# Four weight sums of each gate and up pair: from VectorE to accumulating transfers of GpSimd

**Profile.** The page is one execution under the profiler, slowest core; times in us unless marked ns, Lnnn a source line. Parts: engine busy times, 40 slices in busy tenths (PEclk is TensorE's granted clock), DMA queues, the critical chain, the costliest instruction groups (busy, mean ns, idle before and its releaser), DMA issues.

```text
span 1638.4 us, 23808 instructions
## 1 busy us (share of the span) xinstructions
PE 1601.1 (98%) x9444; PEld 1552.1 (95%) x9444; DVE 1046.5 (64%) x1620; ACT 662.5 (40%) x1068; POOL 81.1 (5%) x50
## 2 busy tenths in 40 slices
PE   6999899999999999999999999999999999999998
PEld 5999889989999999999999888798999999999998
DVE  5433665776776577477654666678767747756764
ACT  4532224553343244144332666555424414423431
POOL 3000100000000000000122122000000000000000
PEclk9999999999999999999999999999999999999999
DMA  4121002121222122212222211031222221221222
GB/s 139 52 65 53 26 27 65 53 77 52 78 78 78 52 78 79 77 52 71 80 70 79 66 44 39 12 91 52 65 80 63 84 71 52 71 84 52 78 77 78
DMA packets 197294, 108.12 MB, mean 66 GB/s; under 512 B 5536, under 2 KB 195104, under 8 KB 197184
## 3 DMA queue, kind: packets, MB, share of 16 engines
q1 hardware_dynamic: 195520, 104.61, 22.7%
q0 software_dynamic: 288, 1.57, 0.3%
q10 hardware_dynamic: 1376, 0.42, 0.1%
HBM read 99.51 MB, written 3.15 MB: 63 GB/s over the span
## 4 chain that ended last, share of the span: by engine, by line
PE 92%; DVE 4%; ACT 1%; issue 1%; DMA 1%; ACTq 0%; DVEq 0%
PE unit_ps L574 15%; PE unit_ps L576 14%; PE unit_ps L575 14%; PE unit_ps L876 13%; PE unit_ps L878 13%; PE unit_ps L877 13%; PE unit_ps L1043 2%; PE misc_ps L1010 1%; PE misc_ps L574 1%; PE misc_ps L576 1%; PE misc_ps L575 1%; PE unit_ps L769 1%; DMA w_raw<-in_ab_w_in 1%; DVE w_lo L1492 1%; DVE negmax L1980 1%
## 5 line engine op out<-in xcount | busy, mean ns | idle before, releaser
L876 PE MATMUL unit_ps<-h_pair,w_hi 128*128 128x384 f32 x1232 | 413.4, 336 | 6.1 <-ACT t L1351 3.7
L878 PE MATMUL unit_ps<-h_pair,w_lo 128*128 128x384 f32 x1232 | 412.2, 335 | 0.0
L877 PE MATMUL unit_ps<-h_pair,w_hi 128*128 128x384 f32 x1232 | 412.2, 335 | 0.0
L574 PE MATMUL unit_ps<-pair_b,w_hi 128*128 128x384 f32 x960 | 323.2, 337 | 6.5 <-DVE w_lo L1492 5.1
L576 PE MATMUL unit_ps<-pair_b,w_lo 128*128 128x384 f32 x960 | 321.3, 335 | 0.0
L575 PE MATMUL unit_ps<-pair_b,w_hi 128*128 128x384 f32 x960 | 321.3, 335 | 0.0
L876 PEld LDWEIGHTS unit_ps<-h_pair,w_hi 128*128 128x128 f32 x1232 | 231.3, 188 | 8.8 <-ACT t L1351 5.0
L877 PEld LDWEIGHTS unit_ps<-h_pair,w_hi 128*128 128x128 f32 x1232 | 231.3, 188 | 0.0
L878 PEld LDWEIGHTS unit_ps<-h_pair,w_lo 128*128 128x128 f32 x1232 | 231.3, 188 | 0.0
L574 PEld LDWEIGHTS unit_ps<-pair_b,w_hi 128*128 128x128 f32 x960 | 180.3, 188 | 8.8 <-DVE w_lo L1492 6.3
L1128 ACT ACTIVATE w_hi<-w_raw 128x1024 fp32r<-128x1024 f32 (+3 forms) x83 | 78.7, 948 | 257.8 <-PE unit_ps L576 194.1
(11 more groups left out here) (255 smaller groups left out, 2061.4 us busy)
## 6 DMA issues: line engine op xcount, KB each, us to landing
w_raw<-in_w_gate SPq DMA_DIRECT2D x22, 512.0 KB, 4.0
w_raw<-in_w_up SPq DMA_DIRECT2D x22, 512.0 KB, 5.2
w_raw_more<-in_w_gate SPq DMA_DIRECT2D x22, 512.0 KB, 4.0
w_raw_more<-in_w_up SPq DMA_DIRECT2D x22, 512.0 KB, 5.2
w_raw<-in_w_down SPq DMA_DIRECT2D x24, 384.0 KB, 3.6
w_raw_more<-in_w_down SPq DMA_DIRECT2D x24, 384.0 KB, 3.5
w_raw<-in_ab_w_in SPq DMA_DIRECT2D x16, 512.0 KB, 4.0
w_raw<-in_c_w_in SPq DMA_DIRECT2D x12, 512.0 KB, 3.8
```

The source lines that it names most:

```text
L574: pe.matmul(out, w_hi, m_hi, start=start, stop=False)
L876: pe.matmul(out, hi, m_hi, start=starts and k == 0, stop=False, skip_group_check=True)
L877: pe.matmul(out, hi, m_lo, start=False, stop=False, skip_group_check=True)
L878: last = pe.matmul(out, lo, m_hi, start=False, stop=k == HK - 1, skip_group_check=True)
```

**Starting point.**

| | before |
|---|---|
| median of 3 runs | 1642.0 us |
| profiled execution, its time | 1640.27 us |
| its span | 1638.4 us |
| TensorE busy | 1601.1 us (98%) |
| VectorE busy | 1046.5 us (64%) |
| ScalarE busy | 662.5 us (40%) |
| GpSimd busy | 81.1 us (5%) |
| HBM read | 99.51 MB, 63 GB/s over the span |

**Task.**

```python
D_MODEL = 1024
FFN_HIDDEN = -(-8 * D_MODEL // (3 * 256)) * 256
...
def swiglu_ffn(x, norm_g, w_gate, w_up, w_down):
    h = rms_norm(x, norm_g)
    return x + (jax.nn.silu(h @ w_gate) * (h @ w_up)) @ w_down

def trunk(x, ab_norm, ab_w_in, gla_up_f, gla_bias_f, gla_up_b, gla_bias_b, gla_out_norm, ab_w_out,
          c_norm, c_w_in, c_q_norm, c_k_norm, c_w_out, ffn_norm, ffn_w_gate, ffn_w_up, ffn_w_down):
    for i in range(DEPTH):
        j = i // 2
        if i % 2 == 0:
            x = ab_mixer(x, ab_norm[j], ab_w_in[j], gla_up_f[j], gla_bias_f[j], gla_up_b[j], gla_bias_b[j],
                         gla_out_norm[j], ab_w_out[j])
        else:
            x = c_mixer(x, c_norm[j], c_w_in[j], c_q_norm[j], c_k_norm[j], c_w_out[j])
        x = swiglu_ffn(x, ffn_norm[i], ffn_w_gate[i], ffn_w_up[i], ffn_w_down[i])
    return x
```

**Change tried.** VectorE no longer makes the four sums. SyncE loads the upper half of the up weights a second time, 256 KB, straight into the sum buffer of the pair (the two buffers alternate by pair). GpSimd issues five transfers within the core's own memory (SBUF) per pair, each 128 x 512 float32 (256 KB), that add their source to their target. In this order: the lower half of up onto the sum buffer, the upper half of gate onto it, the upper half of up onto the upper half of gate in place, the lower half of up onto the upper half of up in place, and the lower half of gate onto the sum buffer. Each waits for the landing of the one whose result it uses, and for the low split that reads what it overwrites. The first two of the next pair are issued behind the last of this one. One more wait (`act_lo`) orders a VectorE write.

```diff
+PAIR_AT = [BASE[f"gate_up{_l}{_c}"] + PRODUCTS * _i for _l in range(2) for _c, _t in enumerate(CHUNKS) for _i in range(_t)]
...
         def product_source(n):
 
             (gate, _), (up, _) = RAW_AT[n]
-            return (raws[gate][:, 0:HK, :], raws[gate][:, HK:, :], wsum[1][:, :, :], raws[gate][:, 0:HK, :],
-                    wsum[0][:, :, :], raws[up][:, HK:, :], wsum[1][:, :, :])[PAIR_OF[n][1]]
+            q, j = PAIR_OF[n]
+            return (raws[gate][:, 0:HK, :], raws[gate][:, HK:, :], wsum[q % 2][:, :, :], raws[gate][:, 0:HK, :],
+                    raws[up][:, 0:HK, :], raws[up][:, HK:, :], wsum[q % 2][:, :, :])[j]
...
+            def first_sum(q, src):
...
+                if q >= 2:
+                    sp.wait_ge(lo_split, PAIR_AT[q - 2] + PRODUCTS - KT)
+                sp.dma_start(wsum[q % 2][:, :, :], src.rearrange("(k p) n -> p k n", p=P)).then_inc(sum_landed[q % 2], 16)
...
                         for mat in (w_gate, w_up):
                             weights(mat[layer][:, (first + i) * P:(first + i + 1) * P], KT)
+                        first_sum(FT * layer + first + i,
+                                  w_up[layer][0:HK * P, (first + i) * P:(first + i + 1) * P])
...
-                    act.wait_ge(sums_ready, 4 * q + {2: 2, 3: 3, 4: 1, 6: 4}[j])
+                    act.wait_ge({2: gate_added, 3: tops_added, 4: ups_added, 6: all_added}[j], 16 * (q + 1))
...
-            def weight_sums(n):
-
-                q, j = PAIR_OF[n]
-                (gate, _), (up, turn) = RAW_AT[n]
-                if j == 1:
-                    dve.wait_ge(weights_landed[up], 16 * turn)
-                    dve.tensor_tensor(wsum[0][:, :, :], raws[up][:, 0:HK, :], raws[up][:, HK:, :], ALU.add).then_inc(sums_ready, 1)
-                    dve.wait_ge(sums_ready, 4 * q + 1)
-                    dve.tensor_tensor(wsum[1][:, :, :], wsum[0][:, :, :], raws[gate][:, 0:HK, :], ALU.add).then_inc(sums_ready, 1)
-                elif j == 2:
-                    dve.wait_ge(sums_ready, 4 * q + 2)
-                    dve.tensor_tensor(raws[gate][:, 0:HK, :], raws[gate][:, 0:HK, :], raws[up][:, 0:HK, :], ALU.add).then_inc(
-                        sums_ready, 1)
-                elif j == 5:
-                    dve.wait_ge(sums_ready, 4 * q + 3)
-                    dve.wait_ge(lo_split, n - KT)
-                    dve.tensor_tensor(wsum[1][:, :, :], wsum[1][:, :, :], raws[gate][:, HK:, :], ALU.add).then_inc(sums_ready, 1)
...
+                        if q:
+                            dve.wait_ge(act_lo, q)
                         dve.wait_ge(p7_kept, q + 1)
...
+                def with_lower_up(q):
+                    up, turn = slots(q)[1]
+                    pool.wait_ge(weights_landed[up], 16 * turn)
+                    pool.wait_ge(sum_landed[q % 2], 16 * (q // 2 + 1))
+                    pool.dma_start(wsum[q % 2][:, :, :], raws[up][:, HK:, :], accum_op=ALU.add).then_inc(up_added, 16)
+
+                def with_upper_gate(q):
+                    gate, turn = slots(q)[0]
+                    pool.wait_ge(weights_landed[gate], 16 * turn)
+                    pool.wait_ge(up_added, 16 * (q + 1))
+                    pool.dma_start(wsum[q % 2][:, :, :], raws[gate][:, 0:HK, :], accum_op=ALU.add).then_inc(gate_added, 16)
+
+                def upper_parts(q):
+                    (gate, _), (up, _) = slots(q)
+                    pool.wait_ge(gate_added, 16 * (q + 1))
+                    pool.wait_ge(lo_split, PAIR_AT[q] - KT + 1)
+                    pool.dma_start(raws[gate][:, 0:HK, :], raws[up][:, 0:HK, :], accum_op=ALU.add).then_inc(tops_added, 16)
+
+                def up_parts(q):
+                    up, _ = slots(q)[1]
+                    pool.wait_ge(tops_added, 16 * (q + 1))
+                    pool.dma_start(raws[up][:, 0:HK, :], raws[up][:, HK:, :], accum_op=ALU.add).then_inc(ups_added, 16)
+
+                def all_parts(q):
+                    gate, _ = slots(q)[0]
+                    pool.wait_ge(lo_split, PAIR_AT[q] + 2 - KT + 1)
+                    pool.dma_start(wsum[q % 2][:, :, :], raws[gate][:, HK:, :], accum_op=ALU.add).then_inc(all_added, 16)
+
+                first, end = FT * layer, FT * (layer + 1)
+                with_lower_up(first)
+                with_upper_gate(first)
+                for q in range(first, end):
+                    upper_parts(q)
+                    up_parts(q)
+                    all_parts(q)
+                    if q + 1 < end:
+                        with_lower_up(q + 1)
+                        with_upper_gate(q + 1)
```

More of the change, by code:

```diff
@@ L399, in trunk_kernel @@
         h_squared = sem("h_squared")
-        sums_ready = sem("sums_ready")
+        sum_landed = [sem(f"sum_landed{j}") for j in range(2)]
+        up_added, gate_added, tops_added, ups_added, all_added = (sem("up_added"), sem("gate_added"), sem("tops_added"),
+                                                                  sem("ups_added"), sem("all_added"))
         h_full, n_ready, hp_hi, hp_lo = sem("h_full"), sem("n_ready"), sem("hp_hi"), sem("hp_lo")
@@ L508, in weights @@
                     weights_landed[slot], 16)
+            def first_sum(q, src):
+                if q == 0:
+                    sp.wait_ge(mixed_lo, HEADS + 2 * FG)
+                    sp.wait_ge(state_sum, 2 * NS)
+                elif q == FT:
+                    sp.wait_ge(qk_lo, len(QK))
+                    sp.wait_ge(pT_done, len(STEPS))
+                if q >= 2:
+                    sp.wait_ge(lo_split, PAIR_AT[q - 2] + PRODUCTS - KT)
+                sp.dma_start(wsum[q % 2][:, :, :], src.rearrange("(k p) n -> p k n", p=P)).then_inc(sum_landed[q % 2], 16)
             def turn_head(i):
@@ L1518, in ahead @@
                     split_lo(m)
-                    if m in PAIR_OF:
-                        weight_sums(m)
             def gain_lo(f, gain, pair, tile):
@@ L1819, in project @@
                 lo(3, f, nsum[:, 0, :])
-                weight_sums(PREP[n][0])
                 lo(4, f, nsum[:, 1, :])
                 split_lo(PREP[n][1])
-                weight_sums(PREP[n][1])
                 fourth(f)
@@ L2055, in _, with weight_sums, slots @@
             keys(3)
+            def weight_sums(layer):
+                def slots(q):
+                    return RAW_AT[PAIR_AT[q]]
+                def with_lower_up(q):
[31 more added lines that the diff above has]
+                        with_upper_gate(q + 1)
+            weight_sums(0)
             squares(2, CHAIN["ffn0"])
@@ L2076, in _ @@
                 pool.tensor_tensor(pair[:, 1, :], T[4][:, :], pair[:, 0, :].bitcast(F32), ALU.subtract).then_inc(qk_lo, 1)
+            weight_sums(1)
 def _tables():
```

**Outcome.** The kernel now needs 5.0% more time.

The changed kernel took 1723.5 us, the median of 4 runs (1722.11 to 1726.83), against 1642.05 us of the kernel before in the same runs: a ratio of 1.0497 (95% interval 1.0479 to 1.0514), 81 us slower. The forecast was 1660 us with a range of 1634 to 1730 us.

What follows compares the result with a forecast made beforehand. TensorE was taken to bound the feed-forward layers at 14.5 us per pair, with GpSimd's transfer chain slightly longer. Over eight chunks, 22 us of stalls less 4 us gained at the entries gave 1660 us, range 1634 to 1730 us.

Steps and rivals of the forecast that it cites:

- The direction: Whole kernel: the change makes it slower, chance 0.57, against 0.30 for faster and 0.13 for within 0.2%.
- The gain at the two entries: Where a layer enters its feed-forward part: VectorE's sums delay it about 3 us per entry; removing them gains 3 to 6 us.
- dangerous place: GpSimd's transfers per pair: 3 x 4.3 + 1.4 = 14.3 us against 14.5 us of TensorE, on the edge.
- head start: Lead of the transfer chain in each chunk of four to six pairs, about 5 us, so only later pairs stall.
- 22 us of stalls: TensorE's stalls over eight chunks, from a chain of 15.8 us per pair, 1.3 us over, after its head start.
- the stated limit: Transfers landing in under 4.2 us keep the chain hidden behind TensorE; only the entries' gain is left, 1637 us.
- The price of an addition alone: Landing of a 256 KB GpSimd transfer: 3.6 us scaled from 768 KB, 4.3 us with the target read as well.
- the 0.5 us for the loads: Extra time per landing with weight loads running beside the chain: 0.5 us, making the chain 15.8 us per pair.

**Why the prediction had the direction but not the size.**

The main cause of the 81 us is that an addition made by a transfer keeps the transfer engines busy for more than twice as long as a copy of the same bytes. With the five additions of a pair turned into plain copies, every wait and load left as it was, the kernel took 1639.8 us in place of 1723.5 us: 0.7 us of all 16 engines per transfer against 1.7 us. A pair's transfers form a loop, three landings in a row and two issues, and with the additions a turn of it took 16.8 us or more in most cases, where TensorE needs 14.5 us.

The extra time is in two of the three steps. In one step GpSimd waits for the third of three transfers issued within 1.1 us: it took 5.7 us with additions and 3.3 us with copies. Three times 1.7 us of all engines are 5.1 us, an estimate that nearly fills this step. The step after it took 4.7 to 5.4 us in most turns, where the copies landed in 2.6 us. The step of the upper parts, which has the weight loads beside it, took 5.3 us in many turns, but a plain copy in its place took 5.0 us or more as well: this length belongs to the loads.

What held. The direction was forecast with a chance of 0.57. TensorE bounds the feed-forward part at 14.5 us per pair (14.56 us measured between pairs), so lighter work on VectorE gains nothing there: with no sums at all the pairs were still 14.56 us apart. The gain at the two entries, said to be 3 to 6 us, exists: with no sums at all the kernel took 1634.7 us, 5 to 7 us less than before. The changed kernel did not get it: the VectorE instruction that starts once per pair started first at 338.4 us, against 337.8 us before. The prediction's dangerous place, a loop of three landings and two issues per pair, was the place of the loss.

The step that failed is the size of that loop: "With 0.5 us more per landing the chain takes 15.8 us, 1.3 us over. Its head start is about 5 us per chunk", from which 22 us of stalls came. Even by these terms the sum is lower: 1.3 us for each of six pairs less 5 us is 2.8 us in a chunk of six, about 17 us in all. And the stated limit, landings under 4.2 us, should by the same sum be (14.5 - 1.4) / 3 = 4.4 us. The measured loss is 81 us, because two terms were too favourable.

- The landings. I put 4.8 us per step. In the trace after, the three steps of one turn are 5.3, 5.7 and 5.4 us (17.4 us with the two issues), and many turns take 16.8 us. The price of an addition alone, 4.3 us, was too high: the shortest step was 3.5 us (2.5 us with a plain copy, so the addition itself cost 1.0 us where I had put 0.7 us, and the copy under it less than the 3.6 us I had put). What was missing is how transfers delay each other. I had priced a pair's transfers one by one, but the next pair's first stands behind two more additions: its step took 5.7 us also with the weight loads of most pairs cut to an eighth, and 3.9 us when it was issued as the first of the three. And the 0.5 us for the loads was too little for the other two steps, which fell from 5.3 and 5.4 us to 3.5 and 4.0 us with the loads cut. Loads and additions together fill the transfer engines: they were busy 76% of the time in a stretch of 85 us, and all of it in one step of 5.2 us within, against 25% before. With the loads cut the time fell to 1653.5 us, with the additions cut to a quarter of their bytes to 1637.1 us, and without the second load of the upper up weights alone to 1709.3 us. Either partner alone is bearable; together they are not.
- The head start. No chunk had one: in each the first distance already grew, by 1.6 to 4.3 us, from 15.5 to 19.4 us in one. In a chunk's first pair the next pair's first transfer stands behind this pair's last, which waits for the low split of the third product, and ScalarE must split the upper-parts sum before it makes the copy that TensorE's third product needs. Issuing that transfer earlier in the first pair of the chunks of six made their first distances 1.5 us shorter each and gave back 9 us in all, so this order explains the smaller part. Putting ScalarE's copy ahead of the split gave back 10 us, but these first distances stayed the same taken together (114 and 115 us) and the granted clock rose at the same time, so it does not show where a head start was lost. The rest of what the first distance loses stays open.

An estimate weighs the two terms. The eight chunks have 36 distances from pair to pair. With the forecast 1.3 us each and no head start they would lose 47 us, with the measured 2.3 us each 83 us. The missing head start is worth about 30 us by this, and the longer turn about 36 us.

With 2.2 to 2.8 us over at three distances, 4 us at the first, and 1.8 us regained at the end, a chunk of six near the middle of the first layer loses 9.8 us. The chunks lose 7 to 14 us each, 81 us together. That the loop binds, and not only the amount of transfer work, is supported by taking one landing out of it: with the upper parts added by VectorE the kernel took 1664.4 us, 59 us less. Had the loss gone with the number of transfers, a fifth fewer would have given 1705 us. The run takes out a landing and a fifth of the transfers at once, so it does not fully separate the two.

TensorE's own busy time grew by 28 us (1601.1 to 1629.4) at the same number of matmuls, and its mean granted clock fell from 0.997 to 0.986: in some stretches of 20 us with stalls the clock was 0.91 or 0.93, and in one near the start of the first chunk, in which TensorE did not stall, 0.83, so for part of them at the lower of its levels, 1.2 GHz in place of 2.4 GHz. How much of the 81 us this adds was not separated. It cannot be the cause of the 16.8 us per pair, since with ScalarE's copy moved ahead of the high split the clock was 0.996 and the distances were the same. It may hold part of the 10 us that this run gained.

Page "DMA: Bandwidth & Descriptors" of the Trainium skill (section "Anatomy of one DMA — SWDGE (gpsimd) path") fits such a transfer as about 2.0 us plus its bytes over 436 GB/s, an estimate of 2.6 us for 256 KB. The plain copies agree, with medians of 2.3 to 2.7 us; the additions, with medians of 3.3 to 4.5 us, do not follow it.

**What to carry to other kernels.**

An addition made by a transfer is not a copy with a bonus: price it by its own occupation of the transfer engines, here 1.7 us of all 16 for 256 KB, and add the transfers queued in front of it and the loads that run beside it before calling a chain hidden. Write such a chain as a loop, count the landings in a row per turn, and compare with the consumer's period; an overrun of 2.3 us or more in most turns was the larger part of 81 us at the end. Work taken from an engine that is idle a third of the time buys only what stands on the path, here about 0.4%, and moving one step of a loop earlier only helps if what that step waits for is there as well.

**What the runs showed of the hardware.**

- The additions took 31968 packets on GpSimd's queue, the copies 17888, for the same 59.26 MB as the profile lists them. Page "Collectives: The Full Stack" of the Trainium skill (section "The bandwidth ceiling: the fold count and why AG ≠ RS ≠ AR") says of a reduction by the transfer engines that it emits a read descriptor for each of its two sources. The packets fit that, without showing it: without the 288 packets of the tables they are 144 per addition and 80 per copy, so 64 more. The time grew more than the packets did, 366 us against 162 us.
- A VectorE instruction that reads two operands from SBUF was held up by a GpSimd add that started with it: 0.61 us became 1.67 us beside an add of 1.26 us. Page "SBUF — State Buffer" of the Trainium skill (section "SBUF: two separate sides") says that the two share a pair of ports which one of them holds for a whole instruction, also where VectorE has two SBUF inputs. The trace agrees in the main, with 1.06 us more beside the 1.26 us. Inside the chunks the pairs stayed 14.56 us apart all the same; VectorE had idle time there.
